# State-space part of a hybrid decoder step: the real half of the read-out table made at the head of VectorE's program

## The diff under test

VectorE's call that makes half 0 of `rr` moves from behind the first two history products and the first step of the sample's attention to the head of its program. Its temporary is no longer `qT_gates` but the place of half 1 of `rr`, so the wait for the sample's masked queries, which are read from `qT_gates`, goes away. GpSimd waits for half 0 to be finished before it makes half 1.

```diff
@@ GpSimd
             tt(cs[:, 0, :, OC], re, im, ALU.subtract)
             tt(cs[:, 1, :, OC], diff, diff, ALU.add)
             pool.wait_ge(stage_done, STAGE_LAG)
+            pool.wait_ge(rr_re, 3 * len(RR_RE))
             out_of_state(nc.gpsimd, pool, 1, u_dm, RR_IM, rr_im, ALU.subtract)
@@ VectorE
+            out_of_state(v, v, 0, rr[:, 1].rearrange("p g c e -> p (g c e)"), RR_RE, rr_re, ALU.add)
             history(0)
             history(1)
             sample.lows(v, 0)
-            v.wait_ge(sample.q_masked, PAIRS)
-            out_of_state(v, v, 0, keep["qT_gates"], RR_RE, rr_re, ALU.add)
             sample.lows(v, 1)
             history(2)
             history(3)
```

## The computation

```python
bu_re = jnp.einsum('ntgc,gpc->ntgp', uf, bb_re)
bu_im = jnp.einsum('ntgc,gpc->ntgp', uf, bb_im)
# x[t] = a * x[t-1] + bu[t], complex, per group g (16) and state p (64)
_, _, x_re, x_im = lax.associative_scan(comb, (a_re, a_im, bu_re, bu_im), axis=1)
y = (jnp.einsum('ntgp,gcp->ntgc', x_re, c_re) - jnp.einsum('ntgp,gcp->ntgc', x_im, c_im))
y = y + d * uf
...
x = x + jnp.concatenate([rms_norm(ya), rms_norm(yb), rms_norm(yc)], axis=-1) @ p['w_out']
```

## The kernel as it stood

| What | Before |
|---|---|
| time, median of three | 857.04 us (853.74 to 858.97) |
| profiled execution: time; span of its slowest core | 856.68 us; 854.9 us |
| spans of the eight cores | 842.4 to 854.9 us |
| busy share of the span, slowest core: TensorE, VectorE, ScalarE, GpSimd | 92%, 61%, 53%, 33% |

### Profiler output for the unedited kernel

One profiled execution on the slowest core, in us unless ns is written; L12 is line 12 of the kernel. 1 busy time (PEld: TensorE's weight loads), 2 busy tenths in 40 slices (PEclk: granted clock), 3 DMA queues, 4 the chain that ended last, 5 costly groups with the idle time before them and its releaser, 6 DMA issues. The chain is left out here.

```text
span 854.9 us, 13655 instructions; the slowest of 8 cores (842.4 to 854.9 us)
## 1 busy us (share of the span) xinstructions
PE 784.8 (92%) x5037; PEld 653.2 (76%) x5037; DVE 517.8 (61%) x1081; ACT 453.7 (53%) x887; POOL 277.9 (33%) x458
## 2 busy tenths in 40 slices
PE   4879899999999999999999899995999979985997
PEld 4879888888888888888888578763986766673883
DVE  4569788464746736647456484254765298456864
ACT  5878888274562643735625554354764233276231
POOL 0022233700378888840000000005879296000000
PEclk9989999999999999999999899996997697987999
DMA  8575443304214034042116261007689550610432
GB/s 257 184 220 183 149 148 111 115 17 139 93 55 148 26 124 130 18 148 68 42 48 181 87 144 13 27 32 195 196 261 284 170 210 17 145 46 8 140 108 107
DMA packets 50895, 102.50 MB, mean 120 GB/s; under 512 B 10618, under 2 KB 36306, under 8 KB 47866
## 3 DMA queue, kind: packets, MB, share of 16 engines
q1 hardware_dynamic: 50828, 101.63, 39.2%
HBM read 81.39 MB, written 19.62 MB: 118 GB/s over the span
## 5 line engine op out<-in xcount | busy, mean ns | idle before, releaser
L790 PE MATMUL tok_ps<-w_hi,x_hi 128*128 128x512 f32 (+2 forms) x512 | 198.7, 388 | 0.0
L791 PE MATMUL tok_ps<-w_lo,x_hi 128*128 128x512 f32 (+2 forms) x512 | 193.2, 377 | 0.0
L792 PE MATMUL tok_ps<-w_hi,x_lo 128*128 128x512 f32 (+2 forms) x512 | 192.1, 375 | 0.0
L765 PE MATMUL ch_ps<-x_hi,w_hi 128*128 128x256 f32 (+1 forms) x432 | 130.1, 301 | 11.7 <-DVE w_lo L1048 11.7
L766 PE MATMUL ch_ps<-x_lo,w_hi 128*128 128x256 f32 (+1 forms) x432 | 122.9, 284 | 0.0
L767 PE MATMUL ch_ps<-x_hi,w_lo 128*128 128x256 f32 (+1 forms) x432 | 122.8, 284 | 0.0
L942 ACT ACTIVATE z<-tok_ps,rs 128x1024 f32<-128x1024 f32 (+2 forms) x38 | 34.0, 908 | 160.2 <-PE tok_ps L792 136.0
L792 PEld LDWEIGHTS tok_ps<-w_hi,x_lo 128*128 128x128 f32 (+1 forms) x512 | 94.5, 184 | 21.8 <-issue 0.5
L791 PEld LDWEIGHTS tok_ps<-w_lo,x_hi 128*128 128x128 f32 (+1 forms) x512 | 94.6, 185 | 20.7 <-issue 0.6
L790 PEld LDWEIGHTS tok_ps<-w_hi,x_hi 128*128 128x128 f32 (+1 forms) x512 | 94.3, 184 | 20.9 <-issue 0.3
L1096 DVE SCALAR_TENSOR_TENSOR xc<-yaT_xa,few,xc 128x256 f32<-128x256 f32 x144 | 83.2, 582 | 29.4 <-ACT xc L911 24.5
(11 more groups left out here) (395 smaller groups left out, 1621.3 us busy)
## 6 DMA issues: line engine op xcount, KB each, us to landing
x_tok<-in_x_tok SPq DMA_DIRECT2D x32, 512.0 KB, 8.6
x_raw<-in_xT SPq DMA_DIRECT2D x15, 1024.0 KB, 7.1
w_ring<-in_w_hist SPq DMA_DIRECT2D x11, 384.0 KB, 4.6
s_cache<-in_w_out SPq DMA_DIRECT2D x8, 512.0 KB, 6.6
mid_v_all<-z SPq DMA_DIRECT2D x20, 192.0 KB, 2.6
mid_kT_all<-kT_stage SPq DMA_DIRECT2D x20, 192.0 KB, 6.0
v_tiles<-mid_v_all SPq DMA_DIRECT2D x20, 192.0 KB, 5.2
mid_u_hist<-z SPq DMA_DIRECT2D x28, 128.0 KB, 2.1
```

The costliest lines, as they stand in the source:

```text
L765: pe.matmul(out, w_hi[:, k, cols], xh[:, k, 0:n], start=(k == 0), stop=False)
L790: pe.matmul(out, xh, w_hi[:, k, c0:c1], start=(k == 0), stop=False)
L791: pe.matmul(out, xh, w_lo[:, k, c0:c1], start=False, stop=False)
L792: last = pe.matmul(out, xl, w_hi[:, k, c0:c1], start=False, stop=(k == KT - 1))
```

## Timing with the edit

New time over old: 0.9919, so faster.

The kernel after takes 847.67 us in the median of ten runs (845.71 to 850.79). The kernel before, run again beside it, takes 855.52 us. The ratio is 0.9919, with a 95% interval of 0.9895 to 0.9944: 6.9 us less. It compares fast runs alone: two runs of the kernel before, of 881.21 and 913.75 us, were slow ones, so 6.9 us is less than the difference of the two medians.

A forecast was written before the change was run, and what follows sets the result against it. TensorE's own order bounds the kernel. Wait 4.6 us, two history products about 1.5 us each and turns of u about 0.8 make 8.4 us on one core, 7.8 us taken for the slowest: 849.2 us, between 846.0 and 853.0.

The forecast's parts named there:

- The main cause: VectorE's six table operations make TensorE wait 4.62 us before history(4); moved into VectorE's idle 8.8 us, they free 4.6 us.
- The clock: Behind the wait, with the clock kept up, history(4) and history(5) save about 1.5 us each, turns of u about 0.8.
- The size of the table and its slot: At block start, VectorE's 6,912 table columns take 8.3 us of its idle 8.8 us, ending near 684.9, before the gather.
- the step that the first history sum is not delayed: At the block's start, the table ends just before the gather of u, so history(0) on VectorE is not delayed.
- that nothing else in the slot is held: In VectorE's idle 8.8 us at the block's start, GpSimd does nothing for most of the time.
- The prediction's sum for core 5 alone: TensorE's gain around history(4) and history(5): wait 4.6 us, products about 1.5 us each, turns about 0.8; 8.4 us together.
- the cores with less clock loss: In the same TensorE stretch, a core whose clock fell for less time gains some 5 to 6 us.
- GpSimd's part: GpSimd's cosine table, no longer beside VectorE's table work, gets quicker; ScalarE's copies behind it don't wait; no size given.
- Everything behind shifts along: Values, w_out loads, gate and projection hang on the history products and shift along; 7.8 us for the slowest core.
- The way to the other side: Table stays at 11.8 us, holds history(0) and GpSimd's masks 3 us, clock falls elsewhere for 10 us; ends at 860 us.

## Review

### Why the prediction was right, and where its steps missed

**The main cause.** VectorE's six table operations stood ahead of the sums by which it frees a history buffer, and TensorE waited 4.3 us for that before its fifth history product (mean of the eight cores, 3.5 to 4.6). The change puts them into the time in which VectorE waited for the gather of u; the wait is gone on every core. With VectorE kept busy for 12.0 us in the old place of the changed kernel, the wait came back (4.2 to 5.6 us) and the time was 0.9982 of the old kernel's, with an interval that holds 1. With the table left in place and only its temporary and waits changed, the time was 0.9993. In the mean of the cores, 4.3 us of wait and 2.8 of clock, less 1.15 lost at the head of the block, and 0.2 from a small VectorE sum that GpSimd no longer held on four cores, make up the 6.1 us at the sample's values.

**The clock.** The prediction added 3.8 us for matmuls at half speed behind the wait, on the core with the longest fall. There, on core 5, all pairs of the two history products behind the wait took 0.95 us and more, at a granted clock of 0.57 over the stretch; after the change pairs take 0.54 to 0.60 us at 1.00 (core 6). A pair of 0.95 us ran at the lower of the array's two levels, 1.2 GHz, one of 0.54 us at the upper, 2.4 GHz. In the mean of the cores, the path from the turns ahead of the fifth product to the first turn of u went from 7.3 to 1.35 us: 4.3 of that is the wait, 1.65 the clock; the turns of u and the next product gave another 1.15. So the clock's term is 2.8 us in the mean. Matmuls put into the old wait kept the clock up (no slow pair on the four cores that were read, where four of eight were slow on each before), so the fall did follow from the idle time. The Trainium skill, page "TensorE: Matmul & The Clock Gate", section "What's actually happening", says that a gate halves the array's clock according to how busy the array has been; the runs agree, with slow pairs behind the idle wait and none behind the filled one.

**The size of the table and its slot.** The prediction put the table at 8.3 us, from one row of 1.23 us without a large GpSimd operation beside it. It took 8.4 us and ended 8.4 us after the block's start: the size held. The slot was read from core 5, where VectorE had been idle for 8.8 us; on the other seven cores it was 7.4 to 7.7 us. So the step that the first history sum is not delayed missed: it started at 8.4 us instead of 7.7 in the mean. TensorE never waited for it.

**The step that missed: that nothing else in the slot is held.** GpSimd makes the sample's three masks at the end of that slot, and they took 2.8 to 3.7 us on the eight cores instead of 1.8. TensorE reached the place of the old wait 1.15 us later than before in the mean, which is why the cores gained 6.1 us at the sample's values and not 7.3.

Only a part of that is shown to be the table's. TensorE waited for the first mask on three cores, 0.9 us on core 1 and 2.47 us on cores 4 and 6, and on the last two the scores behind the wait ran at half speed (4.67 us where 3.00 stood). On core 6, the slowest, the mask began late, when its DMA had landed, and took 0.69 us instead of 0.62, so the table hardly held it; with the table left in its old place, a wait of 2.35 us for a late mask left the scores as slow on one core. On the other five cores TensorE did not wait for the mask at all: its own opening products ran at half speed until 5.0 to 5.8 us after the block's start, and it came to the scores after the mask was done. That is no mark of the change either: with the table left in its old place it was 2.5 to 5.8 us on seven cores. An estimate from the starts and ends of the masks, with the slow scores of core 4 put down to the table too, gives it 0.4 us of the 1.15.

The prediction's sum for core 5 alone, 8.4 us, came out at 8.5 at the kernel by distance and 8.9 at the values; by luck the turns on this core ended equally late in both executions (25.2 us). For the cores with less clock loss it said 5 to 6, and cores 0 to 3 gained 4.2 to 5.6.

**GpSimd's part, to which the prediction gave no price.** It said only that GpSimd's cosine table gets quicker and ScalarE's copies don't wait. Both came: that table ended at 23.0 to 23.3 instead of 27.1 to 28.5 us after the block's start, since VectorE's table no longer ran beside it. One of its operations of 512 columns, before (core 5) and after (core 6):

```profile
692.82 2.32 POOL L1988 TENSOR_TENSOR s_cs<-s_cs,s_uT 128x512 f32<-128x512 f32 x1
```

```profile
692.87 1.19 POOL L1988 TENSOR_TENSOR s_cs<-s_cs,s_uT 128x512 f32<-128x512 f32 x1
```

With the changed order and GpSimd's table held back to 28.6 us, ScalarE's copy of u waited 3.19 us for it on one core, TensorE 2.25 us behind that, the clock fell again on five cores, and the cores kept 3.5 of the 6.1 us. Of the 2.6 us lost, 0.4 came behind the kernel by distance, where a small VectorE sum was held by GpSimd on the same five cores. These 2.6 us are more than the earlier end is worth, since the old table ended at 27.6 us in the mean. An estimate from the old ends, core by core, and the turns of u after the change holds the second group of turns by 0.5 us in the mean, on five cores, where the late table held it by 1.5. So on those cores the old kernel had two waits one behind the other, and the first hid the second. The time of that run, 0.9992 (0.9948 to 1.0036), can't say more exactly how much goes.

**Everything behind shifts along.** 6.1 us at the sample's values, 6.9 at the gate, 6.8 at the end: held. The prediction had 849.2 us and a gain of 7.8 us; measured were 847.67 us and, against the old kernel run again, 6.9 us (the interval of the ratio, 0.9895 to 0.9944, is 4.8 to 9.0 us).

**The way to the other side.** It wanted the table to run at 11.8 us in its new place and hold the first history sum by 3 us. The table ran at 8.4 us, because GpSimd was idle for most of it, and held that sum by 0.7.

What stays open: why the distance between the values and the gate shrank by another 0.8 us, from 38.9 to 38.05 us; no run isolated it. In single executions of four variants of the two kernels it was 38.7 to 40.1 us in the mean, so it may be no effect of the change.

### What to carry to other kernels

Work that depends on nothing of the stage belongs into the wait that opens it, and its worth is the wait that it causes in its old place, with the clock that falls behind it, not its own length. Measure that opening wait on every core, and look at what a second engine does at its end. Before counting on the gain, look also for the next wait behind the one that goes: here a part of the gain hung on a second engine's table ending earlier too, and it did so because the same move ended the overlap of two engines' table work.

### What the runs showed of the hardware

A VectorE sum of 16 x 24 elements, 0.25 us by itself, took 4.49 us when it came 0.07 us after the start of a GpSimd operation with two inputs from SBUF, and ended with it. In the old kernel four of eight cores had it at 2.9 to 3.2 us; in the changed one VectorE came 0.2 to 0.3 us ahead of GpSimd on all eight, and it took 0.24 to 0.26 us. So a small operation can be held for the whole of a large one, and a shift of half a microsecond decides whether it is. It went the other way at the table's new place: on seven of eight cores GpSimd's first mask ended 7.33 to 7.34 us after the block's start, however early it had begun (5.78 to 6.66 us), behind the end of VectorE's fifth table operation at 6.85. VectorE's reduction, with one input, ran beside GpSimd's table without a loss on either: 1.7 us each, with GpSimd's operations at 1.06 to 1.19 us. The Trainium skill, page "SBUF — State Buffer", section "Who interferes with whom", states that a VectorE instruction with two SBUF inputs contends with a GpSimd instruction that reads SBUF, that the ports the two engines share are an exclusive lock and the order of issue decides who blocks, and that a reduction never contends; these rows agree with all three.

With the table left in its old place, a TensorE wait of 3.28 us left the clock up on one core, while one of 1.86 us on another was followed by slow pairs, two of them of 0.95 us. So the cost of such a wait differs between cores by more than its length.
